# v tiles placed before the second block's transposes, eight row buffers in place of four, and nine output adds on VectorE

**Profiler page.** The page is one execution under the profiler, slowest core; times in us unless marked ns, Lnnn a source line. Parts: engine busy times, 40 slices in busy tenths (PEclk is TensorE's granted clock), DMA queues, the critical chain, the costliest instruction groups (busy, mean ns, idle before and its releaser), DMA issues.

```text
span 476.2 us, 7211 instructions; the slowest of 8 cores (473.7 to 476.2 us)
## 1 busy us (share of the span) xinstructions
PE 404.9 (85%) x2402; PEld 219.8 (46%) x2402; DVE 233.1 (49%) x359; ACT 146.7 (31%) x274; POOL 172.6 (36%) x193
## 2 busy tenths in 40 slices
PE   0313589999999999999999999999999999999900
PEld 0212245455555565555555555555555554444400
DVE  0202047673858899794222222222232324787884
ACT  2302466843233433333222222222212221222221
POOL 5200024421600286200122222214221126999995
PEclk9999869999999999999999999999999999999955
DMA  7999986865199250600060000007900007823224
GB/s 156 209 164 163 220 280 218 166 89 88 13 164 170 40 87 3 86 4 3 0 102 0 1 1 0 2 2 91 171 4 1 0 2 223 312 90 134 94 103 162
DMA packets 25941, 45.48 MB, mean 96 GB/s; under 512 B 1464, under 2 KB 17328, under 8 KB 25889
## 3 DMA queue, kind: packets, MB, share of 16 engines
q0 software_dynamic: 17744, 19.92, 29.2%
q1 hardware_dynamic: 8161, 25.10, 15.8%
HBM read 56.13 MB, written 9.27 MB: 137 GB/s over the span
## 4 chain that ended last, share of the span: by engine, by line
PE 66%; POOL 12%; DMA 11%; issue 6%; ACT 2%; DVE 2%; POOLq 0%; SPq 0%; ACTq 0%; DVEq 0%
PE pbk L360 43%; DMA w_a<-w_in 8%; PE pbk L477 6%; PE pbk L472 6%; PE pbk L411 5%; POOL xlo L858 4%; POOL xhi L858 3%; DMA xin<-xp 2%; PE pbk L501 2%; ACT xn L526 1%; PE pbk L384 1%; POOL r L805 1%; DVE xn L649 1%; PE pbk L447 1%; PE pbk L484 1%
## 5 line engine op out<-in xcount | busy, mean ns | idle before, releaser
L850 POOL TENSOR_TENSOR mergedT<-sma,smb 128x412 bf16<-128x412 bf16 (+1 forms) x40 | 38.5, 963 | 159.4 <-DVE smb L767 159.4
L764 DVE TENSOR_TENSOR sma<-pbk,sma 128x412 bf16<-128x412 f32 (+1 forms) x40 | 23.5, 588 | 116.1 <-PE pbk L472 116.1
L360 PE MATMUL pbk<-hT,w_ma 128*128 128x412 bf16 (+1 forms) x320 | 62.4, 338 | 0.0
L360 PE MATMUL pbk<-hT,w_mb 128*128 128x412 bf16 (+1 forms) x320 | 62.4, 338 | 0.0
L501 PE MATMUL pbk<-w_out,mergedT 128*128 128x512 bf16 (+1 forms) x272 | 59.1, 379 | 0.0
L588 ACT ACTIVATE sma<-pbk 128x412 bf16<-128x412 f32 (+1 forms) x40 | 20.6, 515 | 96.2 <-PE pbk L360 96.2
L360 PEld LDWEIGHTS pbk<-hT,w_ma 128*128 128x128 bf16 x320 | 31.0, 97 | 25.5 <-issue 1.2
L360 PEld LDWEIGHTS pbk<-hT,w_mb 128*128 128x128 bf16 x320 | 31.2, 98 | 24.7
L501 PEld LDWEIGHTS pbk<-w_out,mergedT 128*128 128x128 bf16 (+1 forms) x272 | 26.3, 97 | 32.5 <-issue 0.9
L384 PE MATMUL pbk<-ident_b,xn 128*128 128x128 bf16 x128 | 12.9, 262 | 28.8 <-DVE xn L649 28.5
L842 POOL TENSOR_TENSOR ug<-ug,sgb 128x412 bf16<-128x412 bf16 (+1 forms) x20 | 22.6, 1152 | 37.5 <-DVE ug L734 32.0
(11 more groups left out here) (125 smaller groups left out, 534.5 us busy)
## 6 DMA issues: line engine op xcount, KB each, us to landing
xin<-xp SPq DMA_DIRECT2D x8, 512.0 KB, 12.2
xhi<-xp SPq DMA_DIRECT2D x8, 512.0 KB, 7.3
xlo<-xp SPq DMA_DIRECT2D x8, 512.0 KB, 11.3
yp<-xhi SPq DMA_DIRECT2D x8, 512.0 KB, 2.8
yp<-xlo SPq DMA_DIRECT2D x8, 512.0 KB, 2.6
w_scale<-w_ada POOLq DMA_DIRECT2D x2, 1024.0 KB, 20.9
w_shift<-w_ada POOLq DMA_DIRECT2D x2, 1024.0 KB, 32.4
w_ma<-w_in POOLq DMA_DIRECT2D x2, 1024.0 KB, 20.1
```

The lines of the kernel that those rows point to most:

```text
L360: ins = e.matmul(bk[:, 0:c1 - c0], w[:, k, j * 128:(j + 1) * 128], hT[:, k, c0:c1], start=k == 0, stop=k == 7)
L764: e.tensor_tensor(sma[n % 3][:, 0:w], bk[:, 0:w], sma[n % 3][:, 0:w], ALU.mult).then_inc(s("t1"), up("t1", (i, p)))
L850: e.tensor_tensor(mergedT[:, i, c0:c1], sma[n][:, 0:c1 - c0], smb[n][:, 0:c1 - c0], ALU.add).then_inc(s("merged"), up("merged", (i, p)))
```

**Starting point.**

| what | before |
|---|---|
| time, median of 3 runs | 479.23 us (478.0 to 479.38) |
| the profiled execution: time, span of its slowest core | 477.95 us, 476.2 us |
| spans of the 8 cores | 473.7 to 476.2 us |
| PE busy | 404.9 us (85%) |
| DVE busy | 233.1 us (49%) |
| ACT busy | 146.7 us (31%) |
| POOL busy | 172.6 us (36%) |
| chain that ended last, by engine | PE 66%, POOL 12%, DMA 11%, issue 6%, ACT 2%, DVE 2% |

**Reference program.**

```python
def layer(x, c, prefix, pos0, w_ada, b_ada, norm_gain, w_in, pool_w, pool_b, pool_scale,
          sgu_ln_g, sgu_ln_b, sgu_w, sgu_b, w_branch_a, w_branch_b, w_out):
    mod = jax.nn.silu(c) @ w_ada + b_ada
    shift, scale, gate = jnp.split(mod, 3, axis=-1)
    h = rmsnorm(x, norm_gain) * (1.0 + scale[:, None]) + shift[:, None]
    z = h @ w_in                                  # 1024 -> 4608
    a, ga, u, v, gb, ma, mb = jnp.split(z, [int(i) for i in cuts], axis=-1)
    ya, new_pool = pool_mixer(a, prefix, pos0, pool_w, pool_b, pool_scale)
    ya = ya * jax.nn.silu(ga)
    yb, new_v = spatial_gate(u, v, sgu_ln_g, sgu_ln_b, sgu_w, sgu_b)   # LayerNorm of gelu(v)
    yb = yb * jax.nn.silu(gb)
    merged = jax.nn.sigmoid(ma) * (ya @ w_branch_a) + jax.nn.sigmoid(mb) * (yb @ w_branch_b)
    x = x + gate[:, None] * (merged @ w_out)
    return x, new_pool, new_v
# y = rmsnorm(x, final_gain) of the layer's x
```

**Modification.**

- In `order`, the loads, roots and scalings of tiles 4 to 7 are put in between v tiles 0 to 3, and the second block's transposes ("T", 1) and their modulation stand behind the scaling of tile 7, before v tile 3.
- The scaled rows have eight buffers, not four; staging tensors move to other addresses.
- Loads of x rows 1 and 3 are issued by ScalarE's queue. The load of rows 4 waits for the first half of w_v in place of w_a; those of rows 8 and 12 wait for nothing. w_v comes in two halves; GpSimd sets its constant -0.5 behind the issues of the first weights.
- Of the eight modulations of a block, VectorE makes five and ScalarE three, not four each.
- In the last stage, the second half's add of every other tile and of the last one is made by VectorE (`by_dve`), not by GpSimd: 9 of 17 tiles.

```diff
@@ -187,18 +187,18 @@
     st6 = [const(f"st6{i}", [128, 6], F32) for i in range(3)]
 
 
-    xn = [sb(f"xn{i}", [128, D], BF16, O_TEMP + i * 2048) for i in range(4)]
+    xn = [sb(f"xn{i}", [128, D], BF16, (O_TEMP if i < 4 else O_UG) + i % 4 * 2048) for i in range(8)]
     xn_s = sb("xns", [NS, D], BF16, O_C + 12288)
     vg = [sb(f"vg{i}", [128, 512], F32, O_TEMP + 8192 + i * 2048) for i in range(3)]
     cT_f = sb("cTf", [128, 8, NC_GATE], F32, O_TEMP + 8192)
     h_mid = sb("hmid", [128, 8, NS], F32, O_TEMP + 8192 + 2048)
-    stg_pw = sb("stg_pw", [128, 512], F32, O_UG)
-    stg_psc = sb("stg_psc", [128, 512], F32, O_UG + 2048)
-    stg_sw = sb("stg_sw", [128, 4, 128], F32, O_UG + 4096)
-    stg_tril = sb("stg_tril", [128, 1, 128], F32, O_UG + 6144)
-    ones_f = sb("ones_f", [128, 128], F32, O_UG + 6656)
-    pfx = sb("pfx", [120, 2, 512], F32, O_UG + 7168)
-    sel_sb = sb("sel_sb", [120, 128], F32, O_UG + 11264)
+    stg_pw = sb("stg_pw", [128, 512], F32, O_UG + 8192)
+    stg_psc = sb("stg_psc", [128, 512], F32, O_UG + 10240)
+    stg_sw = sb("stg_sw", [128, 4, 128], F32, O_UG + 12288)
+    stg_tril = sb("stg_tril", [128, 1, 128], F32, O_UG + 14336)
+    ones_f = sb("ones_f", [128, 128], F32, O_UG + 14848)
+    pfx = sb("pfx", [120, 2, 512], F32, O_SGA + 8704)
+    sel_sb = sb("sel_sb", [120, 128], F32, O_SGA + 12800)
     lng_bc = sb("lng_bc", [128, 512], F32, O_SGA)
     lnb_bc = sb("lnb_bc", [128, 512], F32, O_SGA + 2048)
     a_rows = sb("a_rows", [32, 512], F32, O_SGA + 4096)
@@ -251,14 +251,14 @@
     for t in (0, 1, 2, 3, SAMPLE):
         order += [("X", t), ("root", t, t + 1), ("xn", t)]
     order += [("T", 0), ("T", "s"), ("mod", "scale"), ("mod", "shift"), ("E", 0), ("E", "s"), ("a", 0)]
-    for t in (4, 5, 6, 7):
-        order += [("X", t), ("root", t, t + 1), ("xn", t)]
-    order += [("T", 1), ("E", 1)]
     for b in range(4):
         if b == 3:
             order += [("a", 3), ("a", 4), ("const", "rest")]
         for i in range(4):
             t = 4 * b + i
+            if b == 0:
+                order += [("X", t + 4), ("root", t + 4, t + 5), ("xn", t + 4)]
+                order += [("T", 1), ("E", 1)] if i == 3 else []
             order += [("v", t)]
             if b < 2 and i > 0:
                 order += [("X", t + 7)]
@@ -320,6 +320,10 @@
     s_order = [k[1:] for k in order if k[0] == "sgu" and k[1] != "s"]
     bank_of = {}
 
+    def by_dve(t):
+
+        return outs.index(t) % 2 == 1 or t == outs[-1]
+
     def columns(t):
 
         return slice(0, NS) if t == SAMPLE else slice(NS + t * 128, NS + (t + 1) * 128)
@@ -345,11 +349,13 @@
             return banks[j]
 
         def wait_weights(name):
+            if name == "v":
+                pe.wait_ge(s("d_v_low"), 16)
             pe.wait_ge(s("d_" + name), at("d_" + name, 1))
 
         def wait_h(b):
             for q in range(b + 1):
-                pe.wait_ge(s("hD"), at("hD", (q, 3)))
+                pe.wait_ge(s("hD"), at("hD", (q, 5)))
                 pe.wait_ge(s("hA"), at("hA", (q, 7)))
 
         def feature_major(key, name, j, p, sem, by):
@@ -373,7 +379,7 @@
                 b = at_[0]
                 views = []
                 for q in range(4):
-                    bk = bank(("T", b, q), "hD" if q < 2 else "hA", (b, 2 * q + 1))
+                    bk = bank(("T", b, q), "hD" if q < 3 else "hA", (b, (1, 3, 5, 7)[q]))
                     views.append(bk[:, :].bitcast(BF16))
                 pe.wait_ge(s("ident_b"), at("ident_b", 0))
                 for i in range(4):
@@ -381,7 +387,7 @@
                     pe.wait_ge(s("xn"), at("xn", t))
                     for k in range(8):
                         c0 = (k % 2) * 512 + i * 128
-                        ins = e.transpose(views[k // 2][:, c0:c0 + 128], xn[x_order.index(t) % 4][:, k * 128:(k + 1) * 128], ident_b[:, :])
+                        ins = e.transpose(views[k // 2][:, c0:c0 + 128], xn[x_order.index(t) % 8][:, k * 128:(k + 1) * 128], ident_b[:, :])
                     ins.then_inc(s("xT"), up("xT", t))
             elif stage == "mod":
                 which = at_[0]
@@ -508,6 +514,8 @@
             act.wait_ge(s("bank"), at("bank", key))
             return bank_of[key]
 
+        for t in (1, 3):
+            e.dma_start(out=x_in[t][:, :], in_=x_rows(t)).then_inc(s(f"d_x{t}"), up(f"d_x{t}", 0, 16))
         for stage, *at_ in order:
             if stage == "c":
                 act.wait_ge(s("d_c"), 16)
@@ -518,9 +526,11 @@
                 act.wait_ge(s(f"d_x{t}"), 16)
                 if t < SAMPLE:
                     n = x_order.index(t)
-                    out = xn[n % 4]
-                    if n > 3:
-                        act.wait_ge(s("xT"), at("xT", x_order[n - 4]))
+                    out = xn[n % 8]
+                    if n > 7:
+                        act.wait_ge(s("xT"), at("xT", x_order[n - 8]))
+                    elif n > 3:
+                        act.wait_ge(s("xn"), at("xn", 1))
                 else:
                     out = xn_s
                 e.activation(out[0:P, :], x_in[t][0:P, :], AF.Square, scale=D ** -0.5, accum_out=ss[0:P, t:t + 1]).then_inc(s("xx"), up("xx", t))
@@ -529,7 +539,7 @@
                 act.wait_ge(s("s1"), at("s1", 0))
                 act.wait_ge(s("shift"), at("shift", 0))
                 act.wait_ge(s("xT"), at("xT", 4 * b + 3))
-                for k in range(4, 8):
+                for k in (4, 6, 7):
                     view = bank_of["T", b, k // 2][:, :].bitcast(BF16)
                     e.activation(hT[:, k, NS + b * 512:NS + (b + 1) * 512], view[:, (k % 2) * 512:(k % 2 + 1) * 512], AF.Identity,
                                  bias=shift[:, k, 16:17], scale=s1[:, k, 16:17]).then_inc(s("hA"), up("hA", (b, k)))
@@ -591,7 +601,9 @@
             elif stage == "out":
                 t = at_[0]
                 P = rows[t]
-                act.wait_ge(s("x_new"), at("x_new", (t, 1)))
+                act.wait_ge(s("x_new"), at("x_new", (t, 0 if by_dve(t) else 1)))
+                if by_dve(t):
+                    act.wait_ge(s("x_dve"), at("x_dve", t))
                 if t != 8:
                     act.wait_ge(s("yy"), at("yy", outs[outs.index(t) - 1]))
                 e.activation(jk[0:P, :], x_out[t][0:P, :], AF.Square, scale=D ** -0.5, accum_out=ss2[0:P, t:t + 1]).then_inc(s("yy"), up("yy", t))
@@ -645,7 +657,7 @@
                 t = at_[0]
                 P = rows[t]
                 dve.wait_ge(s("rr"), at("rr", t))
-                out = xn_s if t == SAMPLE else xn[x_order.index(t) % 4]
+                out = xn_s if t == SAMPLE else xn[x_order.index(t) % 8]
                 e.tensor_scalar(out[0:P, :], x_in[t][0:P, :], rr[0:P, t:t + 1], None, ALU.mult).then_inc(s("xn"), up("xn", t))
             elif stage == "mod":
                 bk = full(("mod", at_[0]))
@@ -671,7 +683,9 @@
                 dve.wait_ge(s("s1"), at("s1", 0))
                 dve.wait_ge(s("shift"), at("shift", 0))
                 dve.wait_ge(s("xT"), at("xT", 4 * b + 3))
-                for k in range(4):
+                for k in (0, 1, 2, 3, 5):
+                    if k == 5:
+                        dve.wait_ge(s("hA"), at("hA", (b, 4)))
                     view = bank_of["T", b, k // 2][:, :].bitcast(BF16)
                     e.tensor_scalar(hT[:, k, NS + b * 512:NS + (b + 1) * 512], view[:, (k % 2) * 512:(k % 2 + 1) * 512],
                                     s1[:, k, 16:17], shift[:, k, 16:17], ALU.mult, ALU.add).then_inc(s("hD"), up("hD", (b, k)))
@@ -786,9 +800,15 @@
                     half, gt = slice(hh * 512, (hh + 1) * 512), gated[(2 * n + hh) % 4]
                     bk = full(("out", t, hh))
                     if n > 1:
-                        dve.wait_ge(s("x_new"), at("x_new", (outs[n - 2], hh)))
+                        if hh == 0 or not by_dve(outs[n - 2]):
+                            dve.wait_ge(s("x_new"), at("x_new", (outs[n - 2], hh)))
+                        else:
+                            dve.wait_ge(s("x_dve"), at("x_dve", outs[n - 2]))
                     gain = gate_s[0:P, half] if t == SAMPLE else gateB[0:P, half]
                     e.tensor_tensor(gt[0:P, :], bk[0:P, :], gain, ALU.mult).then_inc(s("gated"), up("gated", (t, hh)))
+                if by_dve(t):
+                    dve.wait_ge(s("gated"), at("gated", (t, 1)))
+                    add(x_out[t][0:P, 512:D], x_out[t][0:P, 512:D], gt[0:P, :]).then_inc(s("x_dve"), up("x_dve", t))
             elif stage == "fin":
                 t = at_[0]
                 P = rows[t]
@@ -809,8 +829,6 @@
             for key in keys[:-1]:
                 count.place[sem, key] = count.place[sem, keys[-1]]
 
-        e.memset(negh[:, :], -0.5).then_inc(s("negh"), up("negh", 0))
-        pool.wait_ge(s("negh"), at("negh", 0))
         for stage, *at_ in order:
             if stage == "W":
                 name = at_[0]
@@ -822,6 +840,11 @@
                     c0 = 512 * int(name[3])
```

(16 more changed lines are left out.)

**Effect.** The edit saved 1.4% of the run time.

| what | before | after |
|---|---|---|
| time, median | 479.0 us (478.0 to 479.38, 4 runs) | 471.87 us (471.51 to 473.07, 4 runs) |
| spans of the 8 cores, profiled execution | 473.7 to 476.2 us | 466.9 to 470.0 us |
| first matmul of the output stage, median of the 8 cores | 391.2 us | 393.3 us |
| from that matmul to the core's last instruction, the 8 cores | 82.8 to 83.1 us | 74.9 to 75.1 us |
| PE / DVE / ACT / POOL busy on the slowest core | 404.9 / 233.1 / 146.7 / 172.6 us | 404.3 / 238.8 / 143.4 / 164.8 us |

The ratio after to before is 0.9859, with a 95% interval of 0.9834 to 0.9883: about 6.8 us less.

What follows compares the result with a forecast made beforehand. The prediction took the weights' queue to bound the head and GpSimd the end, where the bound would pass to VectorE. Sum: 479.2 - 4 (head) - 7.5 (last stage) = 467.7; forecast 468 us, 8 in 10 between 461 and 474.

Steps and rivals of the forecast that it cites:

- Last stage: 7.5 us less: Last stage: moving nine of 17 adds to VectorE brings the pace to 3.9 to 4.0 us a tile, 7.5 us less.
- 0.45 x 17: Last stage: the saving per tile, 0.45 us, times 17 output tiles, put at 7.5 us.
- the chain after the last tile: End of the kernel: loses one GpSimd add and gains a shorter one, a gain under 1 us.
- The bound passes to VectorE: Last stage: with the adds moved, VectorE instead of GpSimd sets the pace, near 3.9 to 4.0 us a tile.
- VectorE's sum of 7.8 us: Last stage, two tiles: 4 x 0.678 + 2 x 2.042 = 6.8 us, and an add of about 1.0.
- GpSimd, put at 6.7 us for two tiles: Last stage, two tiles: three adds of 1.695 and two roots of 0.80 us, against 8.4 before.
- Head: 4 us less: Head: v tiles 0 to 2 run while rows 4 to 7 arrive; 4 us kept of a possible 6.9.
- VectorE and ScalarE take the v statistics between the rows' normalisations: Head: a cost, the statistics taken in order between rows; with rows starting later, the gain was kept at 4 us.
- the 6.9 of the three v tiles: Head: time of three of block 0's four v tiles on TensorE that could leave the path, 6.9 us.
- Later loads of rows 4 to 7 as a cost: Head: x rows 4 wait for half of w_v, so rows 4 to 7 start some microseconds later.
- The way to slower, a last stage that is serial on the root, 486 us: Last stage: VectorE waits each time for the root, its adds cost 9 us more; slower had chance 0.05.

**Why the prediction was right about the sign and too large by four microseconds.**

The main cause of the measured 6.8 us is the last stage: with nine of its adds moved to VectorE and nothing else changed, the kernel took 469.3 us against 477.7, a ratio of 0.9822 (0.9806 to 0.9838), 8.4 us less. From the first matmul of the output stage to the end a core took 83.0 us before and 75.1 after (medians), 7.9 less. The new head alone made the kernel slower, by a ratio of 1.0037 (1.0021 to 1.0054), 1.8 us. Together they give the whole change (0.9859). The forecast was 468 us in 461 to 474; the time was 471.87. It lies in the range because the range was wide enough for a head that loses; the head's own sign was wrong.

- **Last stage: 7.5 us less, by a pace of 3.9 to 4.0 us a tile. Right in size.** Two tiles take 7.82 us against 8.83 before, 3.91 a tile, and the stage 7.9 us less. (The forecast's own factors, 0.45 x 17, give 7.65.) How the 7.9 us divide between the pace and the chain after the last tile, which was put at under 1 us, no run separates.
- **"The bound passes to VectorE". Only half right.** The sum took the stretched durations (the scaling at 2.042 us) as fixed costs of VectorE, and they are not. The scaling takes 1.27 us with no GpSimd add beside it and up to 2.21 with one, the add 1.26 alone and 2.2 beside the scaling, a small GpSimd instruction 0.19 alone and 1.05 behind the scaling. The two engines bound the stage together. With the second half's add of all 17 tiles on VectorE the kernel took 466.77 us, 2.5 us less than with nine; had VectorE's sum at these prices alone set the pace, it would have gone up.
- **That VectorE's sum of 7.8 us met the measured 7.82 is luck in its parts.** The scalings of two tiles took 1.97 and 2.21 us, close to the two of 2.042, the add 0.69 where 1.0 was put, and a wait of 0.51 us for the root filled the gap. GpSimd, put at 6.7 us for two tiles, took 7.4, because its small instructions stretched (the root's two took 0.500 and 0.860 us in the mean, not 0.252 and 0.550).
- **Head: 4 us less. Wrong; it cost 1.8 us.** The failing step is the term for what it would cost that "VectorE and ScalarE take the v statistics between the rows' normalisations". It was named, but with the later start of the rows it cut only 2.9 us from the 6.9 of the three v tiles. What it set up is a ring through engines that each follow one list: VectorE's v statistics, their root on GpSimd, the next row's root behind it on GpSimd, its scaling on VectorE, and then the next statistics. The second and third turn take 4.3 and 3.9 us on every core, where the rows alone came 1.3 to 2.9 us apart. In the medians of the 8 cores the last transposes of block 1 began at 69.98 us instead of 62.04, 7.9 later; from there to the next projection it took 4.2 us instead of 9.3, 5.1 less; so that projection began at 74.2 us instead of 71.3 (0.7 of these 2.9 us was already there at the first projection of a, 45.8 us for 45.1; with the head alone changed it began at 44.9, so the 0.7 is not the change's).
- **How much of the head's loss is the ring.** With the statistics of those v tiles taken after the rows, the scalings of rows 4 to 7 spread over 8.7 us, against 12.05 with the change and 5.1 before it (medians): the ring accounts for 3.4 of the 7 us. In the trace of that kernel the rows stand behind GELUs and squares of later rows in ScalarE's list; that this is the rest was not tried by a run. The kernel was no faster (472.32 us, one run), because ScalarE then waited 3.4 us for a v buffer, and TensorE 2.1 to 3.2 us for block 2's rows.
- **Later loads of rows 4 to 7 as a cost. Not the cause.** The scaling of row 4 came 0.8 us later than before, that of row 7 7.9 us later (medians). With those loads released as early as before, in the new order, the kernel took 475.36 us, slower by 3.5 us or more: w_v then lands later, and the first turn of the ring waits for a v tile.
- **The way to slower, a last stage that is serial on the root, 486 us. It did not come.** VectorE's wait for the root fell from about 1.0 us a tile to 0.51 for two tiles.

The clock is not the cause of the 2.9 us. After the change the v tile behind the transposes took 3.3 us in the median, 1.5 more than at the full clock; but before the change the four v tiles there took 8.3 us, 1.2 more than the 7.07 of the next block's. Nor would all of it come back: on the slowest core the modulation of block 1 ended at 75.45 us, 0.4 us before the projection began. That core's projection waited for the v tile and not for the modulations, so their new split into five and three cost nothing there; alone it was not run.

**What to carry to other kernels.**

When work is placed "for free" between the steps of another chain, write down every engine's own list in order and follow one turn through all of them: here TensorE's gap was real, but each turn put two GpSimd roots and two VectorE steps in a ring of 4 us. When two engines are both nine tenths busy, compare the durations of their instructions with and without the other beside them before calling one of them the bound; if both stretch, start from the sum of the unstretched times, and see what a move does to it. Time the two halves of a combined change alone: here one half hid a loss of the other.

**What the runs showed of the hardware.**

VectorE and GpSimd held each other up in the last stage where VectorE's instruction had two float32 inputs in SBUF. In the kernel after the change, the scaling on VectorE started 0.13 us behind a GpSimd add of 1.26 us and took 2.21 us instead of 1.27, and a one-column GpSimd instruction started behind it took 1.05 us instead of 0.19; up to 1.72 us was seen with all second halves on VectorE. The multiplication by the gate, which reads one of its two 128x512 inputs from PSUM, kept its mean of 0.68 us (0.678 before, 0.679 after, 0.678 with all second halves on VectorE).

The Trainium skill, "SBUF — State Buffer", section "Who interferes with whom", says that a VectorE instruction with two SBUF inputs contends with a GpSimd instruction that reads SBUF, and calls their shared pair of ports an exclusive lock. The order of starts and ends above agrees: add to 450.61, scaling to 451.69, small instruction to 451.74 us. By that rule an add costs the pair of engines its time once, wherever it is made, so moving it from GpSimd (1.26 us alone) to VectorE (0.69 us alone) lowers the total by 0.57 us each, an estimate from these durations. The step from 9 to 17 moved adds lowered the time by 2.5 us, 0.31 each: less than that, and in that kernel VectorE's add still took 1.26 us beside GpSimd's.
